# Moving part of a convolution and some copies from VectorE to ScalarE and GpSimd

### What does this kernel compute?

```python
def hybrid_layer(x, ...):
    proj = rms_norm(x, norm1_g) @ w_in
    mq, mk, mv, mo, mi, mf, aq, ak, av = jnp.split(proj, ...)
    qk = jax.nn.silu(centred_depthwise_conv(jnp.concatenate([mq, mk], axis=-1), conv_w))  # 5 taps, 1024 channels
    ...                                           # mLSTM over q, k, v in both directions
    o_a = dilated_attention(rope(aq), rope(ak), av)      # 8 heads of 64
    x = x + jnp.concatenate([y_m, y_a], axis=-1) @ w_out
    u = jax.nn.relu(rms_norm(x, norm2_g) @ w_up)
    return x + (u * u) @ w_down
```

### Which lines change?

Per layer of block 1: one more unit is split ahead of three of the evictions; ScalarE makes the first tap of the lower four blocks and the copies to `aq_t` and `kz`; GpSimd makes all five taps of the upper four blocks (nine operations on 128 x 1024, each waiting for the one before); VectorE keeps taps 1 to 4 of the lower four blocks.

```diff
--- before.py
+++ after.py
@@ -248,7 +248,7 @@
 RAISES = {
     "params": (32, 192, 0, 0, 0, 0),
     "pads": (1, 0, 0, 0, 0, 0),
-    "pool_step": (3, 0, 0, 0, 0, 0),
+    "pool_step": (11, 0, 0, 0, 0, 0),
     "peaks_stored": (16, 0, 0, 0, 0, 0),
     "peaks_spread": (32, 0, 0, 0, 0, 0),
     "late_added": (1, 0, 0, 0, 0, 0),
@@ -272,14 +272,16 @@
     "silu_gate": (0, 2, 0, 0, 0, 0),
     "top_exp": (0, 1, 0, 0, 0, 0),
     "gw_low": (1, 2, 0, 0, 0, 0),
-    "dve_step": (47, 114, 0, 0, 0, 8),
+    "dve_step": (41, 114, 0, 0, 0, 8),
     "rs_in": (3, 12, 0, 0, 0, 1),
     "r_made": (2, 0, 0, 0, 0, 0),
+    "first_taps": (1, 0, 0, 0, 0, 0),
     "small_copied": (1, 0, 0, 0, 0, 0),
     "g16_made": (1, 0, 0, 0, 0, 0),
     "abs_made": (1, 2, 0, 0, 0, 0),
     "ag_made": (1, 0, 0, 0, 0, 0),
     "am_made": (1, 0, 0, 0, 0, 0),
+    "far_conv_made": (1, 0, 0, 0, 0, 0),
     "conv_made": (1, 0, 0, 0, 0, 0),
     "pt_made": (8, 0, 0, 0, 0, 0),
     "num_read": (2, 0, 0, 0, 0, 0),
@@ -667,6 +669,18 @@
                     pool.tensor_tensor(wexp[n][:, S:S + P], head_rows[h][:, other], mask, ALU.add)
                     op = pool.tensor_tensor(head_rows[h][:, own], head_rows[h][:, own], mask, ALU.add)
                 op.then_inc(*me.up(s.late_added))
+
+                pool.wait_ge(t_full, tbanks.done(0, layer, 11))
+                pool.wait_ge(t_read, tbanks.done(0, layer, 7))
+                far = conv[:, 4:8, :]
+                taps = pc1[:, PC1["conv"] + 4 * CW:PC1["conv"] + 8 * CW].rearrange("p (b j) -> p b j", j=CW)
+                tap = art[:, 0, :].rearrange("p (b t) -> p b t", b=4)
+                for j in range(CW):
+                    w = taps[:, :, j:j + 1].to_broadcast([P, 4, S])
+                    link(pool.tensor_tensor(far if j == 0 else tap, ct[:, 4:8, j:j + S], w, ALU.mult))
+                    if 0 < j < CW - 1:
+                        link(pool.tensor_tensor(far, far, tap, ALU.add))
+                pool.tensor_tensor(far, far, tap, ALU.add).then_inc(*me.up(s.far_conv_made))
                 if layer == 0:
                     pool.memset(ws_t[:, :, :], 0.0).then_inc(s.nothing_set.sem, 1)
                     pool.wait_ge(s.nothing_set.sem, 1)
@@ -861,6 +875,13 @@
                     op = act.activation(wexp[n][:, lo:hi], src, ACT.Exp, scale=-1.0, bias=small[:, o:o + 1])
                 op.then_inc(*me.up(s.w_exp))
 
+            def first_taps(half):
+
+                for blk in range(4 * half, 4 * half + 4):
+                    o = PC1["conv"] + blk * CW
+                    op = act.activation(conv[:, blk, :], ct[:, blk, 0:S], ACT.Copy, scale=pc1[:, o:o + 1])
+                op.then_inc(*me.up(s.first_taps))
+
             def head_exp(h):
 
                 act.wait_ge(*me.at(s.amax_made, h + 1))
@@ -927,21 +948,35 @@
                 if layer == 0:
                     act.wait_ge(s.masks_landed.sem, 16)
                     act.activation(masks_r[:, :], masks_in[:, :], ACT.Copy).then_inc(s.masks_made.sem, 1)
+                high(9)
                 evict(qk[:, 0, 0:512])
 
+                high(11)
+                evict(qk[:, 0, 512:1024])
+
+                high(12)
+                act.wait_ge(t_read, tbanks.done(0, layer, 7))
+                first_taps(0)
+                for i in range(2):
+                    act.wait_ge(t_full, tbanks.done(0, layer, 8 + i))
+                    act.activation(aq_t[:, 2 * i:2 * i + 2, :].rearrange("p a b -> p (a b)"),
+                                   bank[4 + tbanks.slot(0, layer, 8 + i)][:, :], ACT.Copy).then_inc(t_read, 1)
+                act.wait_ge(*me.next(s.kz_zero))
+                for i in range(2):
+                    b = bank[4 + tbanks.slot(0, layer, 10 + i)]
+                    act.wait_ge(t_full, tbanks.done(0, layer, 10 + i))
+                    for j in range(2):
+                        for e in range(2):
+                            rows_ = slice(64 * e, 64 * e + 64)
+                            op = act.activation(kz[rows_, 2 * (2 * i + j) + e, :], b[rows_, j * S:(j + 1) * S], ACT.Copy)
+                    op.then_inc(t_read, 1)
+                high(13)
                 act.wait_ge(*me.next(s.am_made))
                 act.activation(small[:, 96:112], small[:, 80:96], ACT.Exp, scale=-1.0).then_inc(*me.up(s.em_made))
-                high(9)
-                high(10)
-                evict(qk[:, 0, 512:1024])
-
-                high(11)
-                high(12)
                 head_exp(0)
                 act.wait_ge(*me.at(s.pads, 1))
                 evict(av[:, 0, :, 0:AD], AH)
 
-                high(13)
                 head_exp(1)
                 decay_weights(0)
                 decay_weights(1)
@@ -958,6 +993,7 @@
                 decay_weights(5)
                 head_exp(5)
                 act.wait_ge(*me.next(s.conv_made))
+                act.wait_ge(*me.next(s.far_conv_made))
                 act.activation(conv[:, :, :], conv[:, :, :], ACT.Silu).then_inc(*me.up(s.silu_made))
                 head_exp(6)
                 decay_weights(6)
@@ -1674,14 +1710,13 @@
 
                 def taps(half, j):
 
+                    if j == 1:
+                        dve.wait_ge(*me.at(s.first_taps, half + 1))
                     for blk in range(4 * half, 4 * half + 4):
                         w = pc1[:, PC1["conv"] + blk * CW + j:PC1["conv"] + blk * CW + j + 1]
-                        if j == 0:
-                            op = dve.tensor_scalar(conv[:, blk, :], ct[:, blk, 0:S], w, None, ALU.mult)
-                        else:
-                            op = dve.scalar_tensor_tensor(out=conv[:, blk, :], in0=ct[:, blk, j:j + S], scalar=w,
-                                                          in1=conv[:, blk, :], op0=ALU.mult, op1=ALU.add)
-                    if (half, j) == (1, CW - 1):
+                        op = dve.scalar_tensor_tensor(out=conv[:, blk, :], in0=ct[:, blk, j:j + S], scalar=w,
+                                                      in1=conv[:, blk, :], op0=ALU.mult, op1=ALU.add)
+                    if j == CW - 1:
                         op.then_inc(*me.up(s.conv_made))
                     else:
                         link(op)
@@ -1774,60 +1809,42 @@
                 mlstm_gates()
                 evict(aqk[:, 1, 512:1024])
 
-                low(8)
+                low(9)
                 dve.wait_ge(*me.next(s.am_full))
                 dve.tensor_copy(small[:, 64:96], bank[7][:, 0:32]).then_inc(*me.up(s.am_made))
                 evict(qk[:, 1, 0:512])
 
-                low(10)
+                low(11)
                 dve.wait_ge(*me.at(s.pads, 1))
                 channels(0)
                 evict(qk[:, 1, 512:1024])
 
-                low(11)
                 channels(1)
-                dve.wait_ge(t_read, tbanks.done(0, layer, 7))
-                for i in range(2):
-                    b = tbank()
-                    dve.tensor_copy(aq_t[:, 2 * i:2 * i + 2, :].rearrange("p a b -> p (a b)"), b[:, :]).then_inc(t_read, 1)
-                taps(0, 0)
-                dve.wait_ge(*me.next(s.kz_zero))
-                for i in range(2):
-                    b = tbank()
-                    for j in range(2):
-                        for e in range(2):
-                            rows_ = slice(64 * e, 64 * e + 64)
-                            op = dve.tensor_copy(kz[rows_, 2 * (2 * i + j) + e, :], b[rows_, j * S:(j + 1) * S])
-                    op.then_inc(t_read, 1)
+                me.group += 4
+                low(12)
                 taps(0, 1)
                 peak(0)
-                low(12)
                 taps(0, 2)
+                low(13)
                 evict(av[:, 1, :, 0:AD], AH)
 
                 turned(0)
                 peak(1)
-                low(13)
                 taps(0, 3)
                 turned(1)
                 peak(2)
                 taps(0, 4)
-                taps(1, 0)
                 turned(2)
                 peak(3)
                 low(14)
-                taps(1, 1)
                 dve.wait_ge(*me.at(s.w_exp, 4))
                 normalise(0, 3).then_inc(*me.up(s.normed))
                 turned(3)
                 peak(4)
-                taps(1, 2)
-                taps(1, 3)
                 evict(v[:, 1, :, 0:MD], MH)
 
                 turned(4)
                 peak(5)
-                taps(1, 4)
                 low(15)
                 turned(5)
                 peak(6)
```

### What did one profiled run look like?

How to read it: one execution, slowest core, us unless ns; L and a number is a source line. 1 busy time by engine, 2 the same in 40 slices (tenths; PEclk the granted TensorE clock), 3 DMA queues, 4 the chain that set the end, 5 groups by cost and what they waited for, 6 DMA issues and landing times.

```text
span 2060.8 us, 23900 instructions
## 1 busy us (share of the span) xinstructions
PE 2017.3 (98%) x9546; PEld 1667.0 (81%) x9546; DVE 1584.8 (77%) x1549; ACT 1200.6 (58%) x1075; POOL 141.9 (7%) x172
## 2 busy tenths in 40 slices
PE   9999999999999999999999999999999999999996
PEld 7788888788888787887878888888888888888885
DVE  6887554788555786547779889888888988888897
ACT  5454443454444454433546777777777777777674
POOL 2511000601000101001001000000000000000100
PEclk9999999999999999999999999999999999999998
DMA  7456554425555446454449989898998989899994
GB/s 254 173 182 219 187 188 176 166 100 173 181 184 187 161 163 221 184 184 164 164 161 386 381 335 421 327 422 333 418 396 346 420 329 421 330 417 383 395 408 173
DMA packets 82851, 557.08 MB, mean 270 GB/s; under 512 B 9624, under 2 KB 9784, under 8 KB 19120
## 3 DMA queue, kind: packets, MB, share of 16 engines
q1 hardware_dynamic: 73952, 525.43, 66.1%
q0 software_dynamic: 8784, 30.06, 3.9%
HBM read 540.24 MB, written 15.22 MB: 270 GB/s over the span
## 4 chain that ended last, share of the span: by engine, by line
PE 88%; DVE 7%; DMA 2%; ACT 1%; issue 1%; SPq 0%; DVEq 0%; POOL 0%; ACTq 0%; POOLq 0%
PE bank L2763 14%; PE bank L2765 14%; PE bank L2764 14%; PE bank L2184 13%; PE bank L2186 13%; PE bank L2185 13%; DVE w_lo L1162 3%; PE bank L2258 2%; PE bank L2282 2%; DMA raw<-in_weights 1%; PE bank L2428 1%; ACT w_hi L760 1%; PE bank L2402 1%; PE bank L2644 0%; DVE x_lo L1200 0%
## 5 line engine op out<-in xcount | busy, mean ns | idle before, releaser
L1162 DVE TENSOR_TENSOR w_lo<-raw,w_hi 128x2048 fp32r<-128x2048 f32 x497 | 1131.3, 2314 | 214.4 <-ACT w_hi L760 213.7
L760 ACT ACTIVATE w_hi<-raw 128x2048 fp32r<-128x2048 f32 x497 | 926.7, 1911 | 142.1 <-PE bank L2186 86.9
L2184 PE MATMUL bank<-w_hi,x_hi 128*128 128x512 f32 x944 | 377.5, 400 | 7.0 <-DVE x_lo L1295 3.8
L2186 PE MATMUL bank<-w_lo,x_hi 128*128 128x512 f32 x944 | 369.5, 391 | 0.0
L2185 PE MATMUL bank<-w_hi,x_lo 128*128 128x512 f32 x944 | 368.5, 390 | 0.0
L2763 PE MATMUL bank<-w_hi,xe_hi 128*128 128x512 f32 x896 | 353.5, 395 | 3.5 <-DVE w_lo L1162 3.5
L2765 PE MATMUL bank<-w_lo,xe_hi 128*128 128x512 f32 x896 | 349.4, 390 | 0.0
L2764 PE MATMUL bank<-w_hi,xe_lo 128*128 128x512 f32 x896 | 348.9, 389 | 0.0
L2184 PEld LDWEIGHTS bank<-w_hi,x_hi 128*128 128x128 f32 x944 | 177.9, 188 | 45.4 <-issue 6.3
L2186 PEld LDWEIGHTS bank<-w_lo,x_hi 128*128 128x128 f32 x944 | 177.6, 188 | 38.3
L2185 PEld LDWEIGHTS bank<-w_hi,x_lo 128*128 128x128 f32 x944 | 177.9, 189 | 34.2
(11 more groups left out here) (350 smaller groups left out, 1763.1 us busy)
## 6 DMA issues: line engine op xcount, KB each, us to landing
raw<-in_weights SPq DMA_DIRECT2D x497, 1024.0 KB, 6.9
table<-ws_t POOLq DMA_DIRECT2D x32, 256.0 KB, 3.8
rows_in<-table POOLq DMA_DIRECT2D x7, 512.0 KB, 8.7
table<-rows_out POOLq DMA_DIRECT2D x7, 512.0 KB, 9.2
raw<-in_weights SPq DMA_DIRECT2D x8, 256.0 KB, 6.8
gmax_rows<-peaks POOLq DMA_DIRECT2D x4, 512.0 KB, 5.0
x<-in_x SPq DMA_DIRECT2D x2, 512.0 KB, 6.1
gb<-in_ln_mix_g POOLq DMA_DIRECT2D x2, 512.0 KB, 4.1
```

What stands on the lines that cost most here:

```text
L760: act.activation(w_hi[splits.slot(body, step, k)][:, :], raw[slot][:, :], ACT.Copy).then_inc(*me.up(s.hi_made))
L1162: dve.tensor_tensor(w_lo[slot][:, :], raw[slot][:, :], w_hi[high][:, :].bitcast(F32), ALU.subtract)\
L2184: pe.matmul(out, hi[:, place, rows], w_hi[high][:, cols], start=first, stop=False)
L2186: mm = pe.matmul(out, hi[:, place, rows], w_lo[low][:, cols], start=False, stop=last)
```

### What were the times without the change?

| what | value |
|---|---|
| median of the runs | 2061.78 us |
| profiled execution, its span | 2062.58 us, 2060.8 us |
| PE, DVE, ACT, POOL busy | 2017.3, 1584.8, 1200.6, 141.9 us |
| w_lo subtraction (VectorE), mean of 497 | 2314 ns |
| one tap on VectorE (128x256), median | 479 ns |
| convolution taps of the first layer on VectorE | from 74.74 us, the last group from 110.36 us |
| SiLU over the whole `conv` on ScalarE, first layer | starts at 112.64 us, takes 1.92 us |

### What was predicted before the run?

TensorE, busy for 98% of the span, bounds the kernel, so only its idle stretches can be won. About 3 us per layer over two layers: 2061.8 minus 2 x 3 is 2055.8 us; predicted 2056 us, range 2049 to 2064 us.

### Did it help?

Run time went up by 0.95%.

The kernel became slower: 2082.82 us median of four runs (2077.04 to 2085.24) against 2061.82 us, a ratio of 1.0095 with a 95% interval of 1.0083 to 1.0107. The profiled execution has a span of 2083.2 us, 22.4 us more than before. The prediction was 2056 us with a range up to 2064 us.

What follows compares the result with a forecast made beforehand.

Steps and rivals of the forecast that it cites:

- the exclusive turn: VectorE and GpSimd's shared path in block 1: one engine's turn, held through back-to-back GpSimd work; two VectorE subtractions took 10.73 us.
- heads 1 and 2: VectorE's remaining taps there wait up to 2.5 us each beside GpSimd; later heads run freer, so zero was counted.
- The earlier split: Unit 8 split in VectorE's 3.31 us idle time, unit 10 before the critical eviction; eviction 2 to 3 us earlier.
- strongest way to the other side: Unit 8 collides with the first rotation, the eviction stays late, held taps cost TensorE 2 us per layer: 2066 us.
- The length of GpSimd's part: Nine operations at 2.5 us, 22 us, stretched to 30 or 35 us by turns, ending at 108 to 113 us.
- The clock: Block 1, after the 3.50 us eviction wait: granted clock 0.93 for 20 us, costing 1.4 us more, partly won back.

### Why was the prediction wrong?

**The main cause.** The upper half of the convolution on GpSimd made the kernel slower. With all of the change but this part the kernel took 2063.06 us (ratio 1.0005, 0.9996 to 1.0015); with it 2082.82 us (1.0095). GpSimd's multiply or add of SBUF tensors and VectorE's operation on two SBUF tensors take turns, and a whole instruction is one turn. A VectorE tap of 0.48 us (one multiply-add of the convolution) that meets a GpSimd operation of 1.9 to 2.6 us waits until that has ended: three taps in a row ended 0.28 or 0.29 us after one GpSimd operation each. In the changed kernel four taps took 7.51 us instead of 1.67 us and the following subtraction 3.87 us instead of 2.28 us, just ahead of the first head's attention weights. TensorE waited 8.3 us for these in each of the two layers.

**What showed the turns.** With GpSimd's operations cut to half the width, for the same data and work, four taps took 4.51 us, the longest wait for the weights was 3.9 us and the time 2069.29 us (part of the gain against 2082.82 us is a rotation wait that did not arise in one layer). With memsets in their place, 20.5 us of them instead of 22.1 us of arithmetic, the later taps took 1.67 us for four, TensorE never waited for the weights, and the second layer's rotation began at 373.6 us, as without any GpSimd work there (373.4 us) and not as with the convolution (388.4 us). The Trainium skill ("SBUF — State Buffer", section "SBUF: two separate sides") states this rule for the ports that VectorE and GpSimd share: the pair "is an **exclusive lock**, not a bandwidth split", and for VectorE operations with two SBUF inputs only against a GpSimd operation that reads SBUF. This case's traces agree in both points, by the numbers above.

**The step that failed.** The prediction knew the exclusive turn, read from the rotation in the trace before, and let VectorE's remaining taps at "heads 1 and 2" wait up to 2.5 us each. It then counted these waits as zero for TensorE, because the later heads would run freer; even its own way to a slower kernel gave them only 2 us per layer. They cost 9.9 us per layer (2082.82 against 2063.06 us over two layers), or 8.6 us against the slower of the two groups of runs that the kernel without the GpSimd part has (median 2065.68 us). Two things were wrong in that. The costly waits came ahead of the first head's weights, and the first head can't borrow from later ones: TensorE's order is fixed, and its next product stands behind the first head's result. And the waits add up: between the first head's row maximum and its weights stand four taps and one subtraction, and four of these five waited for a turn, 1.6 to 2.1 us each. The trace before already had this number within reach: the weights were ready at 88.49 us and TensorE waited there for up to 0.8 us, so there was no slack at all. Along that chain the trace after the change has 5.8 us more for the four taps, 1.6 us more for the subtraction and 0.8 us more for a tiny operation ahead of them, together 8.2 us; the weights were made 8.5 us later (96.31 against 87.81 us), and TensorE's longest wait grew by 7.5 us (8.3 against 0.8 us).

**The earlier split: right in its mechanism, wrong in its net.** The change subtracts one more weight unit ahead of three of the evictions, and the prediction counted on about 3 us per layer from an earlier query/key eviction. That eviction did come 3.6 us earlier (64.54 against 68.11 us) and its 3.5 us wait vanished. But the subtraction put ahead collided with the first multiply of the rotation on GpSimd, which now stood behind three VectorE subtractions (43.17 to 49.84 us) instead of two and took 6.56 us instead of 4.35 us. The rotation ended 3.9 us later (72.0 against 68.1 us), and TensorE waited 3.9 us for its rows. The prediction had this as its strongest way to the other side, at 2066 us, and gave it too little weight: with the split and ScalarE's moves the kernel took 2063.06 us, with ScalarE's moves alone 2062.78 us, so the split was worth nothing on balance. Where the rotation wait did not arise it paid: in one execution without the GpSimd convolution the first layer had no such wait, and the program reached the second layer's rotation 4.0 us earlier than before (373.4 against 377.3 us). The second layer had the wait, of 4.0 us, and from there on 2.5 us of that were lost again. With the splits in the old order and the GpSimd part in, the time was 2084.51 us, within 2 us of the whole change.

**The length of GpSimd's part was over-estimated.** Forecast were 2.5 us for each of nine operations and an end 30 to 35 us after the start. Multiplies took 1.9 to 2.1 us and additions 2.4 to 2.6 us, but for one of 4.28 us that waited for VectorE, and the nine went from 80.48 to 102.6 us, 22 us with the waits in. The SiLU over the convolution, which needs this result, started at 122.70 us, 20 us later, so it was not held up by GpSimd.

**ScalarE's part was off the path, as forecast.** With its copies and first tap alone the kernel took 2062.78 us (1.0004, 0.9995 to 1.0014). It matters only beside the GpSimd part: with GpSimd's convolution added to the kernel before and nothing else, the time was 2095.99 us, since VectorE's copies then push an earlier group of four taps (9.19 us) into the same stretch as well.

**The clock.** The prediction took 1.4 us per layer for the clock before. After the 8.3 us wait matmuls took 0.63 to 0.77 us instead of 0.39 us: the granted clock was 0.50 (1.2 GHz) from 92.9 to 103.0 us, which begins inside TensorE's idle time (88.7 to 97.0 us). TensorE's busy time rose by 5.9 us in all. A long wait is paid again in this way, here with a little more than a third of the 15.6 us that the waits grew by.

### What carries over to other kernels?

GpSimd is no free third engine for tensor arithmetic beside a busy VectorE. Before moving work there, list VectorE's operations with two SBUF tensors in that stretch, add one GpSimd instruction's length to each as an estimate (1.6 to 2.1 us here), and follow the sum to the next result that TensorE needs. If the move is made anyway, cut GpSimd's instructions short; and don't read the loss from VectorE's busy share, since a blocked instruction counts as busy.

### What did the runs show beyond this?

- Back-to-back GpSimd operations can hold their turn, but don't always. Before the change, VectorE's subtraction stood from 56.26 us, and four multiplies of the rotation, with no signal between them, ran from 56.51 us at 1.3 us each; only the fifth operation, a subtraction of the same size that waits for a signal, came after it (3.22 us). The prediction took this for the rule. But in the kernel without the GpSimd convolution a subtraction came at 61.52 us, just before the end of the second of these multiplies. It took its usual 2.29 us, and the third multiply, which waits for no signal, took 3.36 us. What decides between the two is open.
- Tiny operations of VectorE on SBUF numbers wait too, even beside memsets, where the taps don't. With memsets in place of GpSimd's arithmetic, `small` 128x2 took 2.15 us at 78.79 us against 0.17 us, and ended at 80.94 us, with the running memset. It carried the scale of the first exponential, and TensorE waited 1.3 us for that. The Trainium skill ("SBUF — State Buffer", section "SBUF: two separate sides") states that an operation in a 2-port mode blocks against any GpSimd operation; the trace would fit, but no run here shows the mode of this operation.
- Who gets a turn first varies by execution. The kernel without the GpSimd convolution had runs in two groups, 2059.2 to 2061.1 us and 2065.1 to 2066.4 us. The profiled one, of the lower group with a span of 2059.3 us, has the 4.0 us rotation wait in one layer only. That the upper group has it in both is my reading, and no run shows it.
